# Keys and values in transposed form: weights stationary, 336 tokens moving, and sums of squares folded to one slot

## The diff under test

Keys and values are computed with 128 columns of weights stationary and 336 tokens moving (16 meta, 64 before, 256 own; the filler is not computed), so that they come out with features on partitions. The 1/rms is multiplied into the rotary table by GpSimd (three operations), the table is transposed by TensorE (six transposes behind unit 19) and copied by ScalarE; VectorE rotates keys with it out of PSUM, in nine operations. Values are scaled by VectorE and transposed back by TensorE, in five transposes behind unit 20. Unit 22, the first of the second gate tile, waits for the low parts of the values, as it writes the bank that they are read from. GpSimd adds two slots of squares of own tokens and four of the halo to one each, so that TensorE sums with three matmuls instead of eight.

```diff
-COLS = HALO + TOK
-U0 = HALO - HIST
+NEAR = META + CHUNK
+FILL = HALO - NEAR
+COLS = NEAR + TOK
+U0 = NEAR - HIST
...
 SQUARES_AT = [6 + i for i in range(KT // 2)]
-ROTATE_AT = (AT["q", 0, Q_UNITS - 1] + 2, AT["q", 1, Q_UNITS - 1] + 1)
+ROTATE_AT = (AT["q", 0, Q_UNITS - 1] + 2, AT["q", 1, Q_UNITS - 1] + 2)
 RSTD_AT = AT_Q1 + 2
 RSTD_ROW_AT = AT_Q1 + 4
-K_AT = AT_Q1 + 9
+V_AT = AT_Q1 + 6
+K_AT = AT_Q1 + 6
+TABLE_AT = AT_Q1 + 5
...
-X_SUMS = KT // 2 - 1 + HALO_STEPS - 1
 SUM_ORDER = (("own", 1), ("halo", 1), ("own", 2), ("own", 3), ("halo", 2), ("own", 4), ("own", 5), ("own", 6),
-             ("halo", 3), ("own", 7))
+             ("own", 7), ("own slots", 1), ("halo", 3), ("halo slots", 2), ("halo slots", 1))
+X_SUMS = len(SUM_ORDER)
...
+                elif rows == "own slots":
+                    nc.gpsimd.tensor_tensor(sq_sum[:, 0, :], sq_sum[:, 0, :], sq_sum[:, 1, :], ALU.add
+                                            ).then_inc(x_sums, 1)
+                elif rows == "halo slots":
+                    nc.gpsimd.tensor_tensor(halo_sum[:, 0:i, :], halo_sum[:, 0:i, :], halo_sum[:, i:2 * i, :], ALU.add
+                                            ).then_inc(x_sums, 1)
...
+            pool.wait_ge(const_in, 16 * N_CONST)
+
+            def by_token(m):
+                return nrm[:, 1, :].unsqueeze(2).unsqueeze(3).broadcast_to([P, 1 + TILES, m, HALF])
+
+            def turned(i, m):
+                return rope[:, :, ts(i, HALF)].unsqueeze(2).broadcast_to([P, 1 + TILES, m, HALF])
+
+            def blocks(a):
+                return rope_k[:, a, :, :].rearrange("p t (v s d) -> p s t v d", v=KVH, s=2)
+            nc.gpsimd.tensor_tensor(rope_k[:, 0, :, :].rearrange("p t (g d) -> p t g d", d=HALF), turned(0, 2 * KVH),
+                                    by_token(2 * KVH), ALU.mult).then_inc(k_scaled, 1)
+            for s in range(2):
+
+                nc.gpsimd.tensor_tensor(blocks(1)[:, s], turned(2 - s, KVH), by_token(KVH), ALU.mult
+                                        ).then_inc(k_scaled, 1)
...
-            def keys_values():
-                act.wait_ge(rstd_ready, 1)
-                for t in range(1 + TILES):
-                    if t < TILES:
-                        act.wait_ge(acc_done, 2 + t)
-                    else:
-                        act.wait_ge(unit_done, AT_Q1)
-                    copy(kv_tok[:, t, :], ps[:, 2 + t, 0:KV_COLS], nrm[:, 1, t:t + 1]).then_inc(kv_evac, 1)
-
-            def values():
-
-                act.wait_ge(kv_evac, 1 + TILES)
-                v_tok = kv_tok[:, :, KVH * DH:KV_COLS]
-                copy(v_raw[0:CHUNK, :, :], v_tok[CHUNK:P, 0:TILES, :]).then_inc(v_moved, 1)
-                copy(v_raw[CHUNK:P, :, :], v_tok[0:CHUNK, 1:1 + TILES, :]).then_inc(v_moved, 1)
+            def key_table():
+
+                act.wait_ge(t_tp, 1)
+                for a, bank in enumerate(TABLE_BANKS):
+                    copy(k_table[:, a, 0:META], ps[:, bank, 0:META]).then_inc(k_table_ready, 1)
+                    copy(k_table[:, a, META:COLS], ps[:, bank, HALO - CHUNK:HALO + TOK]).then_inc(k_table_ready, 1)
 
             def values_high():
+
                 act.wait_ge(zeroed, 7)
-                act.wait_ge(v_moved, 2)
-                v_tok = kv_tok[:, :, KVH * DH:KV_COLS]
-                copy(v_blocks(pad_v(v_h, 0)), v_raw[:].rearrange("p t (v d) -> p t v d", v=KVH)).then_inc(v_hi, 1)
-                copy(v_blocks(pad_v(v_h, 1)), v_tok[:, 1:1 + TILES, :].rearrange("p t (v d) -> p t v d", v=KVH)
+                act.wait_ge(v_tp, 1)
+                copy(v_blocks(v_h[:]), ps[:, 4, :].rearrange("p (w v d) -> p w v d", w=WINDOWS, v=KVH)
                      ).then_inc(v_hi, 1)
                 for r in (0, 32):
-                    copy(meta_v(vm, r), heads(v_tok[0:META, 0, :], KVH)).then_inc(v_hi, 1)
+                    copy(meta_v(vm, r), heads(ps[0:META, 1, 0:KVH * DH], KVH)).then_inc(v_hi, 1)
 
             def keys_high():
-                act.wait_ge(k_tp, 1)
+                act.wait_ge(k_rot, 1)
...
+            def scale_values():
+
+                dve.wait_ge(rstd_ev, 1)
+                dve.wait_ge(unit_done, AT_Q1)
+                tt(v_nrm[:], ps[:, 3, 0:COLS], rstd_row[:], ALU.mult).then_inc(v_scaled, 1)
+
             def rotate_keys():
-                dve.wait_ge(kv_evac, 1 + TILES)
-                n = 1 + TILES
-                k = kv_tok[:, :, 0:KVH * DH]
-                k5 = k.rearrange("p t (v s d) -> p t v s d", v=KVH, s=2)
-                r5 = k_sin[:].rearrange("p t (v s d) -> p t v s d", v=KVH, s=2)
-
-                def table(i, m):
-                    return rope[:, :, ts(i, HALF)].unsqueeze(2).broadcast_to([P, n, m, HALF])
-                tt(k_cos[:].rearrange("p t (g d) -> p t g d", d=HALF), k.rearrange("p t (g d) -> p t g d", d=HALF),
-                   table(0, 2 * KVH), ALU.mult).then_inc(k_chain, 1)
-                tt(r5[:, :, :, 0, :], k5[:, :, :, 1, :], table(1, KVH), ALU.mult).then_inc(k_chain, 1)
-                tt(r5[:, :, :, 1, :], k5[:, :, :, 0, :], table(2, KVH), ALU.mult).then_inc(k_chain, 1)
-                dve.wait_ge(k_chain, 3)
-                for s in range(2):
-
-                    last = tt(k_twice[:, :, :, s, :], k_cos[:].rearrange("p t (v d) -> p t v d", v=KVH),
-                              k_sin[:].rearrange("p t (v d) -> p t v d", v=KVH), ALU.add)
+
+                dve.wait_ge(k_table_ready, 4)
+                for b in range(2 * KVH):
+                    rows, to = ts(b, HALF), ts(b ^ 1, HALF)
+                    tt(k_sin[to, :], ps[rows, 2, 0:COLS], k_table[rows, 1, :], ALU.mult).then_inc(k_chain, 1)
+                tt(k_table[:, 0, :], ps[:, 2, 0:COLS], k_table[:, 0, :], ALU.mult).then_inc(k_chain, 1)
+                dve.wait_ge(k_chain, 2 * KVH + 1)
+                for v in range(KVH):
+                    rows = ts(v, DH)
+                    for s in range(2):
+                        last = tt(k_dup[ts(s, DH), v, :], k_table[rows, 0, :], k_sin[rows, :], ALU.add)
                 last.then_inc(k_rot, 1)
...
             def values_low():
-                dve.wait_ge(v_hi, 4)
-                v_tok = kv_tok[:, :, KVH * DH:KV_COLS]
-                tt(v_blocks(pad_v(v_l, 0)), v_raw[:].rearrange("p t (v d) -> p t v d", v=KVH),
-                   v_blocks(pad_v(v_h, 0)).bitcast(F32), ALU.subtract)
-                tt(v_blocks(pad_v(v_l, 1)), v_tok[:, 1:1 + TILES, :].rearrange("p t (v d) -> p t v d", v=KVH),
-                   v_blocks(pad_v(v_h, 1)).bitcast(F32), ALU.subtract).then_inc(v_lo, 1)
-                tt(meta_v(vm, 64), heads(v_tok[0:META, 0, :], KVH), meta_v(vm, 0).bitcast(F32), ALU.subtract
+                dve.wait_ge(v_hi, 3)
+                tt(v_blocks(v_l[:]), ps[:, 4, :].rearrange("p (w v d) -> p w v d", w=WINDOWS, v=KVH),
+                   v_blocks(v_h[:]).bitcast(F32), ALU.subtract).then_inc(v_lo, 1)
+                tt(meta_v(vm, 64), heads(ps[0:META, 1, 0:KVH * DH], KVH), meta_v(vm, 0).bitcast(F32), ALU.subtract
...
                 if m == 0:
-                    dve.wait_ge(v_lo, 2)
+                    dve.wait_ge(q_rot, 2)
...
-                if n == RSTD_AT + 2:
-                    rotate_keys()
+                if n == V_AT:
+                    scale_values()
                 for m in SPLITS_AT[n]:
                     split(m)
-                if n == RSTD_AT + 2:
+                if n == K_AT:
+                    rotate_keys()
+                if n == V_AT + 1:
                     values_low()
...
+            def key_value_unit(n, i):
+
+                u_h, u_l = unit(n, KV_COLS)
+                kn = UNIT // KV_COLS
+                pe.wait_ge(halo_lo, HALO_STEP * (i + 1))
+                early = n < HIGH_FIRST
+                pe.wait_ge(w_high if early else w_low, n + 1)
+                for kk in range(kn):
+                    k = kn * i + kk
+                    for f in range(2):
+                        o, cols = ps[:, 2 + f, 0:COLS], ts(f, KVH * DH)
+                        mm(o, u_h[:, kk, cols], act_h[:, k, :], start=k == 0, stop=False)
+                        last = mm(o, u_h[:, kk, cols], act_l[:, k, :], start=False, stop=False)
+                        if not early:
+                            last = mm(o, u_l[:, kk, cols], act_h[:, k, :], start=False, stop=k == KT - 1)
+                if early:
+                    pe.wait_ge(w_low, n + 1)
+                    for kk in range(kn):
+                        for f in range(2):
+                            last = mm(ps[:, 2 + f, 0:COLS], u_l[:, kk, ts(f, KVH * DH)], act_h[:, kn * i + kk, :],
+                                      start=False, stop=False)
+                last.then_inc(unit_done, 1)
...
+                if i == 0 and m == 1:
+                    pe.wait_ge(v_lo, 2)
...
                 pe.wait_ge(x_sums, X_SUMS)
-                for s in range(HALO_STEP):
-                    mm(ps[:, 6, 0:2], halo_sum[:, s, :], ones[:, 0:2], start=s == 0, stop=s == HALO_STEP - 1)
```

(116 more changed lines are left out.)

## What the kernel has to compute

```python
hn = rms_norm(h, norm_gain[i])                 # h: 16 meta tokens, then 2048 tokens of 2048 features
proj = hn @ w_in[i]
q, k, v, g_attn, u_pool, g_pool = split(proj)  # 1024 | 128 | 128 | 1024 | 1024 | 1024
q, k = rope(q, pos), rope(k, pos)              # 16 query heads, 2 key/value heads of 64
a = sliding_window_attention(q, k, v, sinks)   # chunk of 64: own and previous chunk, and 16 meta tokens
p = multiscale_pool(u_pool)                    # trailing means of 2, 4, 8, 16 tokens
h = h + concat([a * silu(g_attn), p * silu(g_pool)]) @ w_out[i]
out = rms_norm(h, final_norm_gain)
```

## Baseline

| | before |
|---|---|
| time, median of 3 runs | 337.6 us (337.02 to 338.5) |
| profiled execution, slowest core's span | 335.8 us (cores 333.0 to 335.8) |
| its granted clock | 0.989 (all cores 0.989 to 0.994) |
| TensorE busy | 323.3 us, 96% |
| VectorE busy | 235.4 us, 70% |
| ScalarE busy | 186.6 us, 56% |
| GpSimd busy | 58.8 us, 18% |
| share of TensorE in the chain of work that ended last | 90% |
| waits of TensorE in 0 to 75 us | 3.4 us, all at the start |
| VectorE busy, 35 to 45 us and 60 to 70 us | 10.0 and 7.93 us |

### One profiled run, no edit

The page is one execution under the profiler, slowest core; times in us unless marked ns, Lnnn a source line. Parts: engine busy times, 40 slices in busy tenths (PEclk is TensorE's granted clock), DMA queues, the critical chain, the costliest instruction groups (busy, mean ns, idle before and its releaser), DMA issues.

```text
span 335.5 us, 5128 instructions; the slowest of 8 cores (333.0 to 335.8 us)
## 1 busy us (share of the span) xinstructions
PE 323.3 (96%) x1969; PEld 287.7 (86%) x1969; DVE 235.4 (70%) x333; ACT 186.6 (56%) x337; POOL 58.8 (18%) x59
## 2 busy tenths in 40 slices
PE   8899999999999999999999999999999999999980
PEld 6689888888888899999999889888888888888980
DVE  2578987789986795684796859998965574564411
ACT  4678964493743756444727466846544553643411
POOL 0000749500000020311284302000000030200300
PEclk9999999999999999999999999999999999999996
DMA  6999896037878563544343535648576857665055
GB/s 159 288 327 319 297 318 200 2 102 216 243 211 232 134 225 146 157 159 128 125 158 123 162 125 152 225 142 300 189 227 210 247 170 226 227 197 127 10 115 125
DMA packets 20056, 62.42 MB, mean 186 GB/s; under 512 B 2752, under 2 KB 3520, under 8 KB 19904
## 3 DMA queue, kind: packets, MB, share of 16 engines
q1 hardware_dynamic: 19888, 62.10, 60.6%
q10 hardware_dynamic: 144, 0.01, 0.0%
HBM read 60.00 MB, written 2.10 MB: 185 GB/s over the span
## 4 chain that ended last, share of the span: by engine, by line
PE 90%; issue 3%; DMA 2%; SPq 1%; ACT 1%; DVE 0%; ACTq 0%; POOLq 0%; POOL 0%; DVEq 0%
PE ps L1153 18%; PE ps L1072 16%; PE ps L1074 16%; PE ps L1073 16%; PE ps L1154 9%; DMA raw<-in_weights 2%; PE ps L1098 2%; PE ps L1099 2%; PE ps L1103 2%; PE ps L1242 1%; PE ps L1253 1%; PE ps L1255 1%; PE ps L1241 1%; PE ps L1214 1%; PE ps L1141 1%
## 5 line engine op out<-in xcount | busy, mean ns | idle before, releaser
L774 DVE TENSOR_TENSOR wl<-raw,wh 128x1024 fp32r<-128x1024 f32 x71 | 92.7, 1313 | 33.9 <-ACT wh L516 33.8
L516 ACT ACTIVATE wh<-raw 128x1024 fp32r<-128x1024 f32 (+1 forms) x77 | 78.3, 1025 | 49.9 <-DMA raw<-in_weights 28.8
L1153 PE MATMUL ps<-act,wh 128*128 128x512 f32 x256 | 90.9, 398 | 0.0
L1154 PE MATMUL ps<-act,wl 128*128 128x256 f32 x256 | 71.8, 280 | 0.0
L1153 PEld LDWEIGHTS ps<-act,wh 128*128 128x128 f32 x256 | 48.1, 188 | 11.1
L1154 PEld LDWEIGHTS ps<-act,wl 128*128 128x128 f32 x256 | 48.4, 189 | 0.0
L1072 PE MATMUL ps<-act,wl 128*128 128x258 f32 (+3 forms) x128 | 36.6, 286 | 0.0
L1073 PE MATMUL ps<-act,wh 128*128 128x258 f32 (+3 forms) x128 | 36.2, 283 | 0.0
L1074 PE MATMUL ps<-act,wh 128*128 128x258 f32 (+3 forms) x128 | 36.2, 283 | 0.0
L774 DVE TENSOR_TENSOR xw_l<-raw,xw_h 128x1024 fp32r<-128x1024 f32 x16 | 19.6, 1225 | 16.8 <-ACT xw_h L516 16.7
L516 ACT ACTIVATE xw_h<-raw 128x1024 fp32r<-128x1024 f32 x16 | 17.0, 1060 | 19.7 <-DMA raw<-in_weights 19.6
(11 more groups left out here) (170 smaller groups left out, 639.5 us busy)
## 6 DMA issues: line engine op xcount, KB each, us to landing
raw<-in_weights SPq DMA_DIRECT2D x87, 512.0 KB, 4.4
h<-in_weights SPq DMA_DIRECT2D x11, 512.0 KB, 11.2
h<-in_x_own SPq DMA_DIRECT2D x4, 512.0 KB, 6.4
out<-h SPq DMA_DIRECT2D x8, 256.0 KB, 4.7
raw<-in_weights SPq DMA_DIRECT2D x6, 256.0 KB, 6.1
xt<-in_x_t SPq DMA_DIRECT2D x6, 256.0 KB, 13.1
halo_t<-in_x_halo_t SPq DMA_DIRECT2D x4, 256.0 KB, 12.6
fg<-in_fgain SPq DMA_DIRECT2D x1, 1024.0 KB, 5.5
```

The costliest lines, as they stand in the source:

```text
L516: return nc.scalar.activation(dst, src, ACT.Copy, scale=scale)
L774: tt(split_slot(n, wl, xw_l), raw_buf(n), split_slot(n, wh, xw_h).bitcast(F32), ALU.subtract).then_inc(w_low, 1)
L1153: mm(ps[:, bank, :], w_h, act[:, k, :, HALO:COLS], start=k == 0, stop=False)
L1154: return mm(ps[:, bank, 0:TOK], w_l, act_h[:, k, HALO:COLS], start=False, stop=k == KT - 1)
```

## Expected

TensorE was taken as the limit in the changed stage: 2.8 + 1.1 - 0.7 = 3.2 us less, minus a new wait of about 1.9 us, net 1.3 us less: 336.3 us, range 334.2 to 338.6.

## On the chip

Run time went up by 2.5%.

The changed kernel took 346.9 us (median of 344.65, 346.48, 347.31 and 380.0 us) against 337.6 us before. In the execution of 380.0 us one die ran at a lower granted clock; the median counts it, the ratio leaves it out. The ratio is 1.0246, with a 95% interval of 1.0221 to 1.0271: 2.5% slower, which is 8.3 us. The profiled execution spans 345.5 us on its slowest core, core 3 (339.6 to 345.5 us over the cores; before 335.8 us, on core 7).

What follows compares the result with a forecast made beforehand.

Steps and rivals of the forecast that it cites:

- The product with 336 columns moving saves 2.8 us: Units of keys and values: 24 matmuls of 336 columns at 0.151 us, 3.6 us instead of 4.32; four units save 2.8 us.
- Three matmuls instead of eight for the sums save 1.1 us: Sums of squares on TensorE: eight small matmuls took 1.8 us, three should take 0.7 us, saving 1.1 us.
- GpSimd's three extra additions end just before TensorE asks: Ahead of the sums of squares: GpSimd's added work should end just before TensorE needs it; no wait counted.
- A new wait of 1.9 us ahead of the second gate tile: Before unit 22: values' low parts written at 9.0 us, TensorE there at 7.1 us, so it waits about 1.9 us.
- The five transposes of values cost 0.7 us: On TensorE: five more transposes of values cost about 0.7 us, since six of keys took 0.82 us.
- A wait costs its own length: At unit 22: the wait of about 1.9 us was taken from 3.2 us saved, with no clock term, net 1.3 us.
- All that lies later stays as it was: Behind the changed stage: nothing changes, so the net 1.3 us less reaches the end, 336.3 us.
- The way to the other side: VectorE's nine operations at 0.7 us each, or slowed by GpSimd: wait about 5 us, 339.4 us; over 0.5% slower given 0.17.

## Afterwards

### Why the prediction was wrong

The prediction said 336.3 us (1.3 us faster); it came to 346.9 us, outside the range and on the other side.

The main cause, stated outright: two new waits of TensorE, and its clock at half rate behind them. The first (1.4 to 4.5 us over the cores) is for GpSimd, which now also folds the sums of squares, adding their slots to one, so that TensorE needs three small matmuls instead of eight. The second (3.1 us on every core) is for the low parts of the values, which VectorE writes behind the longer rotation of the keys. The kernel before took 338.0 us on the chip of the experiments, and the changed kernel would take 346.3 us there by its ratio of 1.0246. With the folding alone taken back it took 341.2 us. With the second gate tile freed of the values alone (and the split of the keys four units later) it took 342.5 us. With both taken back, and the new product kept, it took 338.2 us.

- **The product with 336 columns moving saves 2.8 us.** Nearly right: 0.154 us a matmul against an estimate of 0.151, a unit in 3.7 us instead of 4.32. That is 2.5 us over four units, and TensorE was at the sums of squares 2.4 us earlier (mean of eight cores, with both waits removed).
- **Three matmuls instead of eight for the sums save 1.1 us.** Right for TensorE's own work: with the folding alone put into the kernel before, the stretch behind them shrank from 7.3 to 6.2 us, though the kernel took 338.0 us, no less than before.
- **GpSimd's three extra additions end just before TensorE asks.** This step failed, and no row had been given for it. As means of the eight cores, GpSimd had ended 2.7 us ahead of TensorE in the kernel before. In the changed kernel TensorE came 2.3 us earlier. GpSimd's last stretch of additions, which opens with the third part of the halo, began only 1.2 us earlier (44.6 instead of 45.8 us), and from there to its end it took 16.7 us instead of 12.4 us. So 2.7 - 2.3 + 1.2 - 4.3 = -2.7 us: the slack became a wait of 2.6 us in the mean. The slowest core had the longest, 4.5 us, as this stretch began last there, at 46.0 us: ScalarE, which squares the halo for GpSimd, had waited 3.0 us for a load of weights. With the folding taken back in the changed kernel GpSimd ended at 57.5 us instead of 61.3 us, 1.1 us ahead of TensorE, and no core waited. The folds themselves take 4.05 us in the changed kernel (core 3) and 4.08 us in the kernel before (core 7), where they led to no wait in the execution profiled.
- **A new wait of 1.9 us ahead of the second gate tile.** The mechanism was right, the term mis-sized: 3.1 us. Counted from the end of the last unit of queries, TensorE was there after 7.0 us (7.1 forecast), ScalarE's part and VectorE's start of the rotation came at 3.0 us (3.1 forecast), and the low parts were written at 9.9 us (9.0 forecast, though the terms given add up to 8.8). The nine operations of the rotation took 0.53 us each, not 0.4 us, which is the 1.1 us. That four of them use 32 partitions only made none of them shorter.
- **The five transposes of values cost 0.7 us.** A little less: the next unit starts 0.5 us behind the first of them.
- **A wait costs its own length.** This was assumed without being said, and failed. Behind the first wait the granted clock stood at 0.50 on seven of eight cores, for 1.5 to 3.2 us more; the core that kept 1.00 was the one that ended first (339.6 us). Behind the second wait all eight fell. With the folding taken back, six of eight fell behind that wait. There the wait and its clock together put the first transpose of queries at 83.4 us (mean of eight cores) against 79.3 us with both taken back: 4.1 us for a wait of 3.1 us, though the latter still waits 0.4 us just before that transpose.
- **All that lies later stays as it was.** Not quite, and this is why the new product gained nothing even with both waits gone. Of the 2.4 us by which TensorE was ahead at the sums, 1.9 us were gone at the first transpose of queries: about 0.5 us for the transposes of the table, 0.5 us for those of the values, 0.4 us for a wait, and some 0.5 us that no run explains. Of the 0.4 us left at the first score nothing was left at the last gate.
- **The way to the other side** named VectorE's queue ahead of the second gate tile, with 339.4 us. That queue was about half of it; the other half, GpSimd, was dismissed in one sentence.

### What to carry to other kernels

When a change both makes one engine arrive earlier and gives the engine it waits for more work, put the two into one subtraction: slack before, less the time saved, less the work added, with the work priced as it runs beside its neighbours and not alone. If the rest is near zero, expect a wait on some core. Price a wait of TensorE at its length, and as a second case at its length plus the matmuls behind it at half the clock (here 1.4 to 3.2 us more, on most cores but not all). Before shaving matmuls, look at which eviction, fold or low part the next free bank hangs on: here the shorter product gave nothing at the end even with both waits removed.

### What the runs showed of the hardware that was not expected

- A short idleness is enough for a fall of the clock, and not always. After waits for GpSimd of 1.4 and 1.9 us cores 4 and 1 fell to the lower level; after 1.5 us core 5 stayed at 1.00. All stood at 1.00 ahead of it. With the folding taken back, a wait of 3.1 us on every core was followed by a fall on six cores, while cores 2 and 5 stayed at 1.00.
- VectorE takes the same time for 32 partitions as for 128: four products of 32x336 in 2.11 us, one of 128x336 in 0.51 us, four sums of 64x336 in 2.05 us.
- The length of a GpSimd addition is not set by its columns alone. With the folding taken back one of 512 columns took 1.31 us on core 3 (from 37.43 us) and another 4.70 us on core 4 (43.58 to 48.28 us), while VectorE ran three splits of SBUF operands at their usual pace, 1.21 us for one and 2.35 us for two. In the changed kernel those of 256 and of 128 columns took 2.98 us together.
